# A hybrid encoder layer in float32: the final layer norm handed round between four engines, and the low halves of weights made ahead of a neighbouring sum

**Trace summary.** How to read it: one execution, slowest core, us unless ns; L and a number is a source line. 1 busy time by engine, 2 the same in 40 slices (tenths; PEclk the granted TensorE clock), 3 DMA queues, 4 the chain that set the end, 5 groups by cost and what they waited for, 6 DMA issues and landing times.

```text
span 2275.2 us, 38828 instructions
## 1 busy us (share of the span) xinstructions
PE 2251.7 (99%) x16556; PEld 2195.3 (96%) x16556; DVE 1718.8 (76%) x1313; ACT 1046.4 (46%) x1051; POOL 258.8 (11%) x279
## 2 busy tenths in 40 slices
PE   9999999999999999999999999999999999999998
PEld 7999999998889999999999999999999999999997
DVE  5667899985467766677787777778778778878887
ACT  4434566554444556544444444354345335335244
POOL 1010212210022032000000000001112102112102
PEclk9999999999999999999999999999999999999999
DMA  9776767776544587684555445679789689769875
GB/s 280 251 225 168 204 171 191 210 217 220 151 136 131 165 264 227 194 254 145 177 165 184 159 153 175 195 244 240 177 234 243 186 224 255 192 163 294 241 200 177
DMA packets 423281, 459.62 MB, mean 202 GB/s; under 512 B 16377, under 2 KB 398369, under 8 KB 422633
## 3 DMA queue, kind: packets, MB, share of 16 engines
q1 hardware_dynamic: 342416, 357.95, 50.0%
q0 software_dynamic: 36208, 52.90, 13.0%
q10 hardware_dynamic: 44520, 46.80, 6.1%
HBM read 371.12 MB, written 88.05 MB: 202 GB/s over the span
## 4 chain that ended last, share of the span: by engine, by line
PE 85%; DVE 7%; DMA 4%; ACT 2%; issue 2%; SPq 0%; ACTq 0%; DVEq 0%
PE psum L3089 53%; PE psum L2816 17%; PE psum L3058 4%; PE psum L512 4%; DMA raw<-in_w_down 2%; DVE w_lo L2149 1%; PE psum L3034 1%; PE psum L2896 1%; PE psum L2979 1%; PE psum L2993 1%; PE psum L2808 1%; DVE w_lo L1702 1%; DMA x_rows<-in_x_prompt 0%; PE psum L2975 0%; ACT w_hi L1026 0%
## 5 line engine op out<-in xcount | busy, mean ns | idle before, releaser
L3089 PE MATMUL psum<-x_e_hi,w_hi 128*128 128x288 f32 x1600 | 474.6, 297 | 1.6 <-DVE w_lo L2149 1.6
L3089 PE MATMUL psum<-x_e_hi,w_lo 128*128 128x288 f32 x1600 | 474.2, 296 | 0.0
L3089 PE MATMUL psum<-x_e_lo,w_hi 128*128 128x288 f32 x1600 | 466.8, 292 | 0.0
L3089 PE MATMUL psum<-x_b_hi,w_hi 128*128 128x288 f32 x1536 | 456.0, 297 | 4.2 <-DVE w_lo L2276 2.4
L3089 PE MATMUL psum<-x_b_hi,w_lo 128*128 128x288 f32 x1536 | 455.2, 296 | 0.0
L3089 PE MATMUL psum<-x_b_lo,w_hi 128*128 128x288 f32 x1536 | 448.0, 292 | 0.0
L3089 PEld LDWEIGHTS psum<-x_e_lo,w_hi 128*128 128x128 f32 x1600 | 304.7, 190 | 0.0
L3089 PEld LDWEIGHTS psum<-x_e_hi,w_hi 128*128 128x128 f32 x1600 | 300.6, 188 | 3.8 <-DVE w_lo L2149 3.4
L3089 PEld LDWEIGHTS psum<-x_e_hi,w_lo 128*128 128x128 f32 x1600 | 299.9, 187 | 0.0
L3089 PEld LDWEIGHTS psum<-x_b_hi,w_hi 128*128 128x128 f32 x1536 | 288.6, 188 | 6.4 <-DVE w_lo L2276 3.1
L3089 PEld LDWEIGHTS psum<-x_b_lo,w_hi 128*128 128x128 f32 x1536 | 292.7, 191 | 0.1
(11 more groups left out here) (432 smaller groups left out, 4863.4 us busy)
## 6 DMA issues: line engine op xcount, KB each, us to landing
raw<-in_w_down SPq DMA_DIRECT2D x61, 1024.0 KB, 7.2
raw<-in_w_up SPq DMA_DIRECT2D x54, 1024.0 KB, 6.5
raw<-in_w_in SPq DMA_DIRECT2D x34, 1024.0 KB, 7.3
a_even<-in_w_down SPq DMA_DIRECT2D x30, 1024.0 KB, 7.6
raw<-in_w_out SPq DMA_DIRECT2D x24, 1024.0 KB, 5.5
a_even<-in_w_up SPq DMA_DIRECT2D x24, 1024.0 KB, 6.7
h_scratch<-c_tile ACTq DMA_DIRECT2D x48, 288.0 KB, 2.6
down_scratch<-c_tile POOLq DMA_DIRECT2D x45, 288.0 KB, 5.8
```

The costliest lines, as they stand in the source:

```text
L3089: mm = pe.matmul(PS[:, bank, 0:HALF], w, x[:, k, :], start=(k + n == 0), stop=(k == UK - 1 and n == 2))
```

**Starting point.**

| what | value |
|---|---|
| runs of the kernel before | 2274.35, 2276.84, 2278.02 us; median 2276.84 |
| the profiled execution | 2276.95 us, its span 2275.2 us |
| busy: PE, PEld | 2251.7 us (99%), 2195.3 us (96%) |
| busy: DVE, ACT, POOL | 1718.8 (76%), 1046.4 (46%), 258.8 us (11%) |
| chain that ended last, by engine | PE 85%, DVE 7%, DMA 4%, ACT 2%, issue 2% |
| HBM read and written | 371.12 and 88.05 MB, 202 GB/s over the span |

**Task.**

```python
x   = LN1(alpha * x + concat(rms(y_A), rms(y_B), rms(y_C)) @ w_out)
hdn = square(relu(x @ w_up))                 # w_up (2048, 8192)
x   = LN2(alpha * x + hdn @ w_down)          # w_down (8192, 2048)

def _layer_norm(x, g, b):
    mu = mean(x, -1); var = mean(square(x - mu), -1)
    return (x - mu) * rsqrt(var + 1e-5) * g + b
```

**Change tried.**

1. `superblock`: the low half of unit n+4 is made ahead of the next superblock's `sigma2`.
2. The turn to each `first_products`: the low half of A+2 is made ahead of the `combine` into HE7 instead of behind it.
3. `block_f`: the low half of unit n+2 is made ahead of `sigma4_f`.
4. LN2: tile (1,1) goes whole through ScalarE (`row_centred`, 128x2048) and GpSimd (two passes of 128x2048), and POOL stores it. Tiles (0,0), (0,1) and the rest of half 0 are gained on VectorE and shifted on TensorE, by three diagonals and nine pieces of 512 columns (`LAST_ROWS`); ScalarE copies seven pieces out, VectorE two. GpSimd no longer has the rest of half 0.

The diff, with unchanged lines mostly left out, and the indentation cut:

```diff
@@ -68,6 +68,7 @@
 AFTER = (((0,), (1,)), ((2,), (3, 4)), ((5,), (6,)), ((7,), (8,)), ((9,), (10,)), ((11,), (12,)), ((13,), (14,)))
+LAST_ROWS = ((1, 0), (1, 1), (0, 0), (0, 1), (1, 2), (1, 3), (0, 2), (0, 3), (2, 0))
 P_F = ((0, 0), (0, 1), (0, 2), (0, 3), (1, 0))
@@ -989,16 +990,19 @@
     sp.dma_start(y_prompt[288:416, :], ROWS_1[:, 0, :]).then_inc(out_rows, 16)
-    sp.wait_ge(rows_c, 16 + 4)
-    sp.dma_start(y_prompt[416:512, :], ROWS_1[0:96, 1, :]).then_inc(out_rows, 16)
-    sp.dma_start(y_sample[0:32, :], ROWS_1[96:128, 1, :]).then_inc(out_rows, 16)
-    for c in range(2):
-        at = slice(D // 2 * c, D // 2 * c + D // 2)
-        sp.wait_ge(row_y, 1 + c + 1)
-        sp.dma_start(y_prompt[0:128, at], ROWS_0[:, 0, at]).then_inc(out_rows, 16)
-    sp.wait_ge(out_rows, 16 * 9 + STORED)
-    sp.wait_ge(out_rows_p, 16 * 8)
+    for n in (1, 3, 5, 6):
+        sp.wait_ge(rows_c, 16 + n + 1)
+        t, c = LAST_ROWS[n]
+        at = slice(512 * c - (0 if n == 6 else 512), 512 * c + 512)
+        sp.dma_start(y_prompt[128 * t:128 * t + 128, at], row_tile(0, t)[:, at]).then_inc(out_rows, 16)
+    sp.wait_ge(row_y, 2)
+    sp.dma_start(y_prompt[0:128, 1536:2048], ROWS_0[:, 0, 1536:2048]).then_inc(out_rows, 16)
+    sp.wait_ge(row_y, 3)
+    for q in range(2):
+        sp.dma_start(y_prompt[256:288, QC4 * q:QC4 * q + QC4], ROWQ[0][32 * q:32 * q + 32, :]).then_inc(out_rows, 16)
+    sp.wait_ge(out_rows, 16 * 10 + STORED)
+    sp.wait_ge(out_rows_p, 16 * 6)
     sp.wait_ge(stores, 16 * 6 + STORED)
@@ -1638,26 +1642,21 @@
-    def row_centred(h, t, n):
+    def row_centred(t, n):
         act.wait_ge(row_rs, n)
-        r = row_tile(h, t)
-        act.activation(r, r, ACT.Identity, bias=NM[:, 3 * h + t:3 * h + t + 1], scale=RST[:, 3 * h + t:3 * h + t + 1]).then_inc(row_z, 1)
-    def rstd_diagonal(h, n):
-        act.wait_ge(row_rs, n)
-        act.activation(DIAG[h], ident[:, :], ACT.Identity, scale=RST[:, 3 * h + 1:3 * h + 2]).then_inc(rs_diag, 1)
-    def tile_copy(n, h, c):
+        r = row_tile(1, t)
+        act.activation(r, r, ACT.Identity, bias=NM[:, t:t + 1], scale=RST[:, 3 + t:4 + t]).then_inc(row_z, 1)
+    def row_out(n):
+        t, c = LAST_ROWS[n]
         act.wait_ge(rows_t, 16 + n + 1)
-        act.activation((ROWS_0, ROWS_1)[h][:, 1, 512 * c:512 * c + 512], PS[:, 4 * (1 - h) + c, :], ACT.Copy).then_inc(rows_c, 1)
+        act.activation(row_tile(0, t)[:, 512 * c:512 * c + 512], PS[:, n, :], ACT.Copy).then_inc(rows_c, 1)
     for v in range(7):
-        if v == 5:
-            rstd_diagonal(1, 2)
-            row_centred(1, 2, 2)
+        if v >= 5:
+            row_centred(v - 4, 2)
         for s in AFTER[v][0]:
@@ -1668,14 +1667,16 @@
     row_sds(2, 0)
-    for c in range(4):
-        tile_copy(c, 1, c)
-    rstd_diagonal(0, 3)
-    row_centred(0, 2, 4)
-    for c in range(4):
-        tile_copy(4 + c, 0, c)
-        act.wait_ge(rows_c, 20 + c + 1)
-        act.dma_start(y_prompt[128:256, 512 * c:512 * c + 512], ROWS_0[:, 1, 512 * c:512 * c + 512]).then_inc(out_rows, 16)
+    act.wait_ge(row_rs, 3)
+    for t in (1, 0, 2):
+        act.activation(DIAG[t], ident[:, :], ACT.Identity, scale=RST[:, t:t + 1]).then_inc(rs_diag, 1)
+        if t == 1:
+            row_out(0)
+    for n in range(1, 7):
+        row_out(n)
+    act.wait_ge(row_y, 3)
+    for q in range(2, 4):
+        act.dma_start(y_prompt[256:288, QC4 * q:QC4 * q + QC4], ROWQ[0][32 * q:32 * q + 32, :]).then_inc(out_rows, 16)
@@ -2318,10 +2319,10 @@
         dve.tensor_tensor(VV[q][:, :, :], PS[:, 4:6, 0:HALF], VV[q][:, :, :], ALU.add).then_inc(post, 1)
+        lo_1b(n + 4, q, S11[q])
         if then is None:
             sigma2(g + 1, 1 - q)
-        lo_1b(n + 4, q, S11[q])
         dve.wait_ge(unit_done, n + 3 + 3)
@@ -2345,6 +2346,7 @@
             factor_rest(F3, HE7, 7 * then + 10)
+            lo_a(then, 2)
             dve.wait_ge(f_lo, I_F + 7 * then + 10)
@@ -2373,7 +2375,7 @@
         for a in range(8):
-            if a < 6:
+            if 0 < a < 6:
                 lo_a(su, a + 2)
@@ -2432,7 +2434,6 @@
     g, n, _ = block_f(0)
-    lo_a(su, 2)
     combine(e6, e7, e1, 4 * su + 6, minus=True)
@@ -2459,9 +2460,9 @@
         dve.tensor_tensor(VV[q][:, :, :], PS[:, 0:2, 0:HALF], VV[q][:, :, :], ALU.add).then_inc(post, 1)
+        lo_1b(n + 2, 1, S10F[q])
         dve.wait_ge(lo_done, n + 3)
         sigma4_f(g, q)
-        lo_1b(n + 2, 1, S10F[q])
         if not final:
@@ -2528,19 +2529,25 @@
         r = row_tile(h, t)[:, c]
-        dve.scalar_tensor_tensor(r, r, MV[:, 3 * h + t, 0:1], GR[:, c], ALU.subtract, ALU.mult).then_inc(row_g, 1)
-    def shift(n, h, t, c):
-        r = row_tile(h, t)[:, c]
-        dve.wait_ge(row_g, n)
-        dve.scalar_tensor_tensor(r, r, RST[:, 3 * h + t:3 * h + t + 1], BR[:, c], ALU.mult, ALU.add).then_inc(row_y, 1)
+        dve.scalar_tensor_tensor(r, r, MV[:, 3 * h + t, 0:1], (GQ if t == 2 else GR)[:, c], ALU.subtract, ALU.mult).then_inc(row_g, 1)
+    def shift():
+        r = row_tile(1, 0)[:, :]
+        dve.wait_ge(row_g, 1)
+        dve.scalar_tensor_tensor(r, r, RST[:, 3:4], BR[:, :], ALU.mult, ALU.add).then_inc(row_y, 1)
+    def row_out(n):
+        t, c = LAST_ROWS[n]
+        dve.wait_ge(rows_t, 16 + n + 1)
+        dve.tensor_copy(row_tile(0, t)[:, 512 * c:512 * c + 512], PS[:, n % 8, :]).then_inc(row_y, 1)
         dve.wait_ge(row_rs, 2 * n - 1)
-        dve.scalar_tensor_tensor(NM[:, 3 * h:3 * h + 3], MV[:, 3 * h:3 * h + 3, 0], -1.0, RST[:, 3 * h:3 * h + 3], ALU.mult, ALU.mult).then_inc(row_rs, 1)
+        if h:
+            dve.scalar_tensor_tensor(NM[:, :], MV[:, 3:6, 0], -1.0, RST[:, 3:6], ALU.mult, ALU.mult).then_inc(row_rs, 1)
@@ -2568,13 +2575,12 @@
     row_stats(10)
-    shift(1, 1, 0, slice(0, D))
+    shift()
     row_stats(11)
     add_y0(6)
-    gain(1, 1, slice(0, D))
     row_stats(14)
@@ -2582,10 +2588,12 @@
         gain(0, 1, at)
-        gain(0, 0, at)
         if c == 0:
             row_rstd(2, 0)
-        shift(4 + 2 * c, 0, 0, at)
+        gain(0, 0, at)
+    gain(0, 2, slice(0, QC4))
+    row_out(7)
+    row_out(8)
@@ -2767,19 +2775,20 @@
-    def gain_and_shift(h, n):
-        r = ROWQ[h][:, :]
+    def gain_and_shift(h, t, n):
+        r = row_tile(h, t)
         pool.wait_ge(row_z, ROW_Z + n)
-        chain(pool.tensor_tensor(r, r, GQ[:, :], ALU.mult))
-        chain(pool.tensor_tensor(r, r, BQ[:, :], ALU.add))
+        chain(pool.tensor_tensor(r, r, (GQ if t == 2 else GR)[:, :], ALU.mult))
+        chain(pool.tensor_tensor(r, r, (BQ if t == 2 else BR)[:, :], ALU.add))
     pool.wait_ge(gb_in, GB_IN)
-    for h, n in ((1, 1), (0, 2)):
-        gain_and_shift(h, n)
-        for q in range(4):
-            to = y_sample[32:64] if h else y_prompt[256:288]
-            pool.dma_start(to[:, QC4 * q:QC4 * q + QC4], ROWQ[h][32 * q:32 * q + 32, :]).then_inc(out_rows_p, 16)
+    gain_and_shift(1, 1, 1)
+    pool.dma_start(y_prompt[416:512, :], ROWS_1[0:96, 1, :]).then_inc(out_rows_p, 16)
+    pool.dma_start(y_sample[0:32, :], ROWS_1[96:128, 1, :]).then_inc(out_rows_p, 16)
+    gain_and_shift(1, 2, 2)
+    for q in range(4):
+        pool.dma_start(y_sample[32:64, QC4 * q:QC4 * q + QC4], ROWQ[1][32 * q:32 * q + 32, :]).then_inc(out_rows_p, 16)
@@ -3271,15 +3280,24 @@
     pe.wait_ge(gb_in, GB_IN)
-    for h in (1, 0):
-        if h == 0:
+    def bias(n):
+        t, c = LAST_ROWS[n]
+        pe.matmul(PS[:, n % 8, :], ident[:, :], (BQ if t == 2 else BR)[:, 512 * c:512 * c + 512], start=True, stop=False)
+    for n in range(8):
+        if n == 4:
             pe.wait_ge(rows_c, 16)
-        for c in range(4):
-            pe.matmul(PS[:, 4 * (1 - h) + c, :], ident[:, :], BR[:, 512 * c:512 * c + 512], start=True, stop=False)
-        pe.wait_ge(rs_diag, DIAG_AT + 1 - h)
-        for c in range(4):
-            pe.wait_ge(row_g, 2 if h else 3 if c < 2 else 5)
-            pe.matmul(PS[:, 4 * (1 - h) + c, :], DIAG[h], (ROWS_0, ROWS_1)[h][:, 1, 512 * c:512 * c + 512], start=False, stop=True).then_inc(rows_t, 1)
+        bias(n)
+    for n, (t, c) in enumerate(LAST_ROWS):
+        if n == 8:
+            pe.wait_ge(rows_c, 16 + 1)
+            bias(n)
+        if n in (0, 2, 8):
+            pe.wait_ge(rs_diag, DIAG_AT + (0, 2, 8).index(n))
+        pe.wait_ge(row_g, 6 if n == 8 else n // 2 + 2)
+        pe.matmul(PS[:, n % 8, :], DIAG[t], row_tile(0, t)[:, 512 * c:512 * c + 512], start=False, stop=True).then_inc(rows_t, 1)
```

More of the change, by code:

```diff
@@ L130, in encoder_step @@
         RST = sb("row_rstd", [128, 6])
-        NM = sb("row_minus_mean", [128, 6])
-        sb("align_64_bytes", [128, 18])
+        NM = sb("row_minus_mean", [128, 3])
+        sb("align_64_bytes", [128, 21])
         GM, L1G, L1B = (VT1[:, 16 * i:16 * i + 16] for i in range(3))
@@ L283, in encoder_step @@
         PSF = PS[:, :, :].rearrange("p b c -> p (b c)")
-        DIAG = [HB10_F[:, k, 0:128] for k in range(2)]
+        DIAG = [HB10_F[:, k, 0:128] for k in range(3)]
```

**Estimate beforehand.** TensorE, busy 99% of the span, was taken as the bound, and LN2's chain on VectorE at the end. 2276.95 + 4.85 (projections) - 1.8 (LN2) = 2280.0, less 0.1 to the median: 2279.9 us, range 2272 to 2284.

**Outcome.** Run time stayed within half a per cent, up by 0.20%.

The changed kernel takes **2281.27 us** (median, 2278.75 to 2284.35), beside it the kernel before 2276.28: ratio **1.0020, 95% interval 1.0014 to 1.0026**. It is slower by 0.14 to 0.26%, some 5 us. 2279.9 us was forecast; the number came out closer than its terms did.

A forecast was written before the change was run, and what follows sets the result against it.

The forecast's parts named there:

- Part 1, -1.65: `superblock`: with the low half ahead of `sigma2`, two TensorE waits of 0.59 and 1.05 us go, 1.65 us faster.
- all that an earlier low half can give back: Projections, 907 to 2253 us: TensorE's waits for low halves, 3.2 us in five and 2.4 us in three.
- Part 2, +5.4: Three full turns to `first_products`: the moved low half makes a series through VectorE and ScalarE, 5.4 us slower.
- 3.25, 1.55 and 0.6: Forecast delays in us at the turns su = 0, 1 and 2, from a series of 18.4 us.
- the 1.32 that "stays": Turn su = 0: TensorE's wait of 1.32 us before A+2, forecast to remain after the change.
- the rival of the free turns: Turns: ScalarE's order has slack, so the moved low half costs nothing there; total 2271.6 us, chance 0.14.
- Last phase, +1.1: `block_f`: 1.5 us late through part 2 and `sigma1_f`'s load, less 0.4 for small waits, 1.1 us slower.
- Part 4, -1.8: LN2: less VectorE work, partly offset by GpSimd holding VectorE; the end comes 1.8 us earlier.
- ScalarE's centring: LN2: ScalarE finishes centring tile (1,1) at 2245.4 us, when GpSimd's two passes start.
- the shift held: LN2: VectorE's `shift` waits for GpSimd's wide pass until 2250.3 and ends at 2252.5, 2.5 us late.
- VectorE not held a second time: LN2: the rival had GpSimd's second pass hold the shift too, 4.9 us later; total 2284.9 us, chance 0.15.
- +4.85: Sum forecast for the projections, in us: -1.65 for `superblock`, +3.25, +1.55 and +0.6 for turns, +1.1 for `block_f`.

The follow-up runs named there:

- the last layer norm alone: Only the new LN2 (part 4 of the change), projections as before, against the kernel before: 2277.29 us, ratio 0.9998 (0.9989 to 1.0007).
- part 1 alone: Only the `superblock` edit, against the kernel before, run on two chips: 2269.31 us, ratio 0.9962, and 2273.44 us, ratio 0.9986.
- The experiment on ScalarE's order: Part 2's edit, with ScalarE making the high half of A+3 ahead of F7's high part, against the kernel before: 2279.18 us, ratio 1.0007.
- parts 1 and 3 together: Only the `superblock` and `block_f` edits, turns and LN2 as before, against the kernel before: 2272.85 us, ratio 0.9974 (0.9964 to 0.9984).
- Part 2 alone: Only the low half of A+2 moved ahead of the `combine` into HE7, against the kernel before: 2285.63 us, ratio 1.0029 (1.0017 to 1.0041).

**Why the prediction came out as it did.**

The number was off by 1.4 us, and slower was the right direction within the range. Two of its terms were wrong by more, in opposite directions; that the total came so near is in part luck.

**Part 1, -1.65: the size was off, and the reason was not the one given.** The prediction took TensorE's waits as "all that an earlier low half can give back". The twelve losses of about 0.2 us up to 1450 are in no row of that view; they are 2.2 us (515.6 to 513.3), shown by the kernels with and without part 1. And the waits that were counted are, in place and size, not the kernel's but that execution's: with the same projections the last layer norm alone shows 0.13 where the earlier trace rows has 1.05, 0.22 where the earlier trace rows has 1.32, and none over 0.1 near those of the earlier trace rows; its section from 1418 to 1909 us is 485.91 us, before's 490.45. Their kind does belong to the order that part 1 changes: waits like those of the earlier trace rows, at the first matmul of a unit n+4, add up to 1.64, 1.43, 0.95 and 0.17 us in the four profiles without part 1, and none of 0.1 us or more is in the ten with it. From the first mark to the last high half, kernels with the projections of part 1 alone take 1327.4, 1327.5, 1328.0 and 1330.3 us, those with the projections of before 1334.7 and 1331.0: by these part 1 is worth 0.6 to 7.3 us, by the ratios 3.2 and 8.7.

**Part 2, +5.4: right.** Measured in waits: 2.88 and 1.20 at the first two turns, and 1.18 less the 0.77 that goes at the third, 4.5; each a little under its 3.25, 1.55 and 0.6. The section from 1418 to 1909 us takes 490.5 to 493.4 us in the five profiles with parts 1 to 3 and 484.6 to 486.2 in the four with part 1's projections, some 6 us. The places and the waiting low half (4.97 against "4.8 us") are as laid out. The waits at A+2, the 0.77 and the 1.32 that "stays" (1.43 after), are not the kernel's: at su = 0 it is 1.24, 1.61 or under 0.1 in other profiles with part 2. The 2.22 at A+3 comes with and without it, as long as ScalarE's order is the old one. The experiment on ScalarE's order shows the cause, and removes the rival of the free turns.

**Last phase, +1.1: near.** Waits 2.24 us there against 1.30. `sigma1_f` still waits for its load, but TensorE's wait behind it varies from execution to execution (0.55 here, nothing to 1.24 in the other four with parts 1 to 3), so that the 0.94 fits may be chance.

**Part 4, -1.8: wrong; the tail grew by 2.5.** Three steps held: ScalarE's centring at 2245.45, the shift held, from 2249.89 to 2254.45, and VectorE not held a second time. The step that failed is the sentence "TensorE's pieces (0.43 each) and ScalarE's copies ... lie beside this". 0.43 is one matmul instruction; a piece is two, 0.86. Nine biases and nine pieces are 15.5 us of TensorE, and they can't begin before the last transposes. The last copy from PSUM was put at an end of 2268.9 on before's clock, 31.1 us into the tail; it ended at 37.1. The earlier trace rows held the warning: TensorE was busy 15.17 us of 22.2, nearly as long as VectorE's 16.25, and the rows of before above show its pieces back to back from 2254.42 to 2268.3. So "there LN2's chain on VectorE sets the end" was only half of it. VectorE's work was taken away where TensorE bound just as closely, and TensorE got two pieces more (1.7 us). On top came two things: the late shift left TensorE idle 2.65 us, and the clock fell, which cost 1.6; and GpSimd's second pass was itself pushed late (6.46), so that its work on the rest tile met VectorE's copies of statistics (1.15 instead of 0.52). The gains began 24.7 us into the tail, where the prediction had 23.6: these 0.6 us, and about as much by the slower transposes (1.51 instead of 0.85).

**The sum.** In the two profiles the projections cost 1.47 us (-2.24 + 0.95 + 2.76) where +4.85 was forecast, and the tail 2.49 where -1.8 was: 3.4 less and 4.3 more, and the two errors cancel. By ratio, parts 1 and 3 together, part 2 and part 4, each alone, add up to -5.9 + 6.6 - 0.5 = +0.2 us, and the whole is +4.6. Each of the three is uncertain by 2 to 3 us, so their sum is by about 4 (an estimate from their intervals): the parts neither confirm nor refute the total.

Open: why an execution has the waits of the earlier trace rows or not, why part 1's two ratios differ by 5.5 us, whether part 3 costs anything, and what part 4 costs in the time.

**What to carry to other kernels.**

When an operation is moved ahead of another, write down the line of both engines that feed it: here VectorE's free move put a `combine` behind a wait, and ScalarE's own order turned that into a series; swapping two ScalarE instructions took back about 5 us. Take a second profile of the same kernel before pricing single waits: here four of the five that were counted were gone, or down to 0.22 us and less, in another profile of the same projections. Read the weight loads' waits beside TensorE's: a repeated loss of 0.2 us that the matmul rows hide added up to 2.2 us, and the waits that they show to 1.64. Before taking work from the busiest engine of a short stage, add up the next one's, instruction by instruction, as the rows count them.

**What the runs showed of the hardware.**

**The lock on a wide pass.** GpSimd's pass of 128x2048 takes 4.60 us, and VectorE's shift with two SBUF inputs, begun 2.19 us into it, takes 4.56 instead of 2.44. It ended at 2254.45, 2.15 after the pass's 2252.30, a little under the 2.44 that it takes alone: nearly all of it was done behind the pass. It went first although GpSimd's next pass began at 2252.38; that one took 6.46 instead of 4.60. The last layer norm alone repeats all three (4.61, 4.57 and 6.46), and beside passes of 512 the shift took 2.61. The Trainium skill, *SBUF — State Buffer*, "Who interferes with whom", says of VectorE's two-port modes that whoever issues first has the shared ports for the whole instruction and the other blocks, and of a VectorE instruction with two SBUF inputs that it contends with a GpSimd instruction that reads SBUF. The trace agrees for passes of 2048, and adds that after the release the turn went to the waiting VectorE.

**The clock.** After 2.28 us without a matmul, with the LN2 of before (part 2 with ScalarE's order changed), the same fall is seen:

```profile
2257.00:2259.00 2.00, 2.00 (x4) 0.94 (x3) 1.93 (x6) 0.39 (x2) 0.00 (x0) 0.50 0.00 0
```

Its first four biases took 5.15 us instead of 3.60, and its tail is 40.45 us instead of 37.4 to 38.3. TensorE's last piece ended 1.7 us later in the tail than in the profile before (32.2 instead of 30.5); the rest of the 3 us came behind it and isn't explained. Part 2 alone had 1.88 us idle at the same place and stayed at 1.00.
